# Moving loads of x, evictions and norm sums in the issue order of a two-branch decoder layer

### What is the reference?

```python
hn = rmsnorm(x, mix_norm_w)                      # x: (8, 4096, 1024) f32
aq, ak, av, ag, hq, hf, hi, hg = split(hn @ w_in)    # eight blocks of 512 columns
# attention branch: 8 heads of 64, partial rotary on aq, ak
attn = mixture over (window, dilation) in ((128, 1), (512, 4), (2048, 16))
       of causal dilated windows; outputs summed, divided by the summed denominators
# recurrence branch: 4 heads of 128, chunks of 64
f = lb + (1 - lb) * sigmoid(hf)
rec = hgrn2_chunked(silu(hq), 1 - f, hi, log(f))
y_attn = head_rmsnorm(attn) * silu(ag)
y_hgrn = head_rmsnorm(rec) * silu(hg)
out = rmsnorm(x + concat(y_attn, y_hgrn) @ w_out)
```

### What was edited?

The second step's rows of x are asked for before the first query stores, once the weights ak have landed, and not between the query and the key stores. GpSimd asks for the second half of the weights F only when the second tile of x is there, and for Q and the rest only when the fourth is. On VectorE a group's eviction comes ahead of the mask of its step and one unit earlier (ADD_LAG from LAG + 1 to LAG). The norm sums stand between the two products with V of a pair, and their lag and that of scale and gate grow by one unit. On ScalarE the reciprocal root stands ahead of the squares.

```diff
--- before.py
+++ after.py
@@ -375,6 +375,10 @@
                     e.wait_ge(s_RO, 2 * st + k + 1)
                     e.dma_start(out=rot_v[:, 8 * k:8 * k + 8, tsl], in_=t[:]).then_inc(s_roo, 16)
 
+            e.wait_ge(s_W["ak"], 32)
+            for j in H4:
+                e.wait_ge(s_hn, j + 1)
+                e.dma_start(out=xt[j][:], in_=x_v[1][:, j, :]).then_inc(s_xt[j], 16)
             for st in range(NST):
                 tsl = slice(st * 512, (st + 1) * 512)
                 if st:
@@ -383,10 +387,6 @@
                 for c in H4:
                     e.wait_ge(s_qst, 4 * st + c + 1)
                     e.dma_start(out=qk_d[c][:, tsl], in_=qst[c % 2][:]).then_inc(s_qo[c % 2], 16)
-                if st == 0:
-                    for j in H4:
-                        e.wait_ge(s_hn, j + 1)
-                        e.dma_start(out=xt[j][:], in_=x_v[1][:, j, :]).then_inc(s_xt[j], 16)
                 for c in H4:
                     e.wait_ge(s_kst, 4 * st + c + 1)
                     e.dma_start(out=qk_d[4 + c][:, tsl], in_=kst[c % 2][:]).then_inc(s_ko[c % 2], 16)
@@ -1016,8 +1016,13 @@
                 e.wait_ge(s_rab, n + 4)
                 e.tensor_tensor(out=RO2[:], in0=ra, in1=rb, op=ALU.add).then_inc(s_RO, 1)
 
-            for k in KINDS:
+
+            for n, k in enumerate(KINDS):
                 for m in range(2):
+                    if (n, m) == (0, 1):
+                        e.wait_ge(s_xt[1], 16)
+                    if n == 1 and m == 0:
+                        e.wait_ge(s_xt[3], 16)
                     e.dma_start(out=W[k][:, 4 * m:4 * m + 4, :], in_=win_v[:, 4 * m:4 * m + 4, WCOL[k]:WCOL[k] + 512]).then_inc(s_W[k], 16)
             for n, (t, val) in enumerate(((stC, 0.0), (attm[0], 0.0), (attm[1], 0.0), (vst[0], 1.0), (vst[1], 1.0))):
                 if n == 4:
@@ -1184,7 +1189,7 @@
             prob_prev[g] = seen.get(prob(g).name)
             seen[prob(g).name] = g
 
-        ADD_LAG, SQ_LAG, SUM_LAG, Y_LAG = LAG + 1, LAG + 2, LAG + 3, LAG + 5
+        ADD_LAG, SQ_LAG, SUM_LAG, Y_LAG = LAG, LAG + 2, LAG + 4, LAG + 6
         NSTEP = NU + Y_LAG + 1
 
         def sums_at(step, lag):
@@ -1329,8 +1334,9 @@
                 for g in (step - LAG, step - LAG + 1):
                     if 0 <= g < NU and has_values(g):
                         values(g)
-                for n in pair_sums_at(step, SUM_LAG):
-                    norm_sums(n)
+                    if g == step - LAG:
+                        for n in pair_sums_at(step, SUM_LAG):
+                            norm_sums(n)
             e.wait_ge(s_LNRb, NSUM)
             e.nop().then_inc(s_end["pe"], 1)
 
@@ -1365,10 +1371,10 @@
             for step in range(0, NSTEP, 2):
                 for g in pair(step):
                     unit(g)
+                for n in pair_sums_at(step, SUM_LAG):
+                    rsqrt(n)
                 for n in pair_sums_at(step, SQ_LAG):
                     squares(n)
-                for n in pair_sums_at(step, SUM_LAG):
-                    rsqrt(n)
             e.wait_ge(s_Rrb, NSUM)
             e.nop().then_inc(s_end["act"], 1)
 
@@ -1429,11 +1435,11 @@
                 e.tensor_copy(out=WO[:, m, :], in_=wso[:]).then_inc(s_WO, 1)
 
             for step in range(NSTEP):
-                if step < NU and units[step][1] == "a":
-                    mask(step)
                 g = step - ADD_LAG
                 if g in closes:
                     evict(g)
+                if step < NU and units[step][1] == "a":
+                    mask(step)
                 for n in sums_at(step, Y_LAG):
                     scale(n)
                     gate(n)
```

### Where does the old version spend its time?

One profiled execution on the slowest core, in us unless ns is written; L12 is line 12 of the kernel. 1 busy time (PEld: TensorE's weight loads), 2 busy tenths in 40 slices (PEclk: granted clock), 3 DMA queues, 4 the chain that ended last, 5 costly groups with the idle time before them and its releaser, 6 DMA issues.

```text
span 1057.5 us, 20279 instructions; the slowest of 8 cores (1044.6 to 1057.5 us)
## 1 busy us (share of the span) xinstructions
PE 895.9 (85%) x5721; PEld 483.8 (46%) x5792; DVE 594.9 (56%) x888; ACT 620.6 (59%) x992; POOL 423.2 (40%) x518
## 2 busy tenths in 40 slices
PE   0794989989899899998997887887788988789996
PEld 0342445445444454444543455554555655533442
DVE  2364455476464755646525358656657467556666
ACT  1352556456555674655744477877677877734443
POOL 5032245545246453563524554665173462600000
PEclk9997899999999999999999968978888989989999
DMA  9982423415234142241225474458465270069988
GB/s 190 160 149 94 137 64 105 111 41 156 50 105 111 36 142 60 76 137 41 70 54 143 123 180 115 126 145 185 139 153 153 78 185 22 15 245 291 298 293 302
DMA packets 126651, 139.56 MB, mean 132 GB/s; under 512 B 67152, under 2 KB 108752, under 8 KB 126032
## 3 DMA queue, kind: packets, MB, share of 16 engines
q1 hardware_dynamic: 111424, 126.33, 41.0%
q0 software_dynamic: 8448, 8.39, 5.7%
q10 hardware_dynamic: 6672, 3.54, 1.3%
HBM read 104.42 MB, written 42.21 MB: 139 GB/s over the span
## 4 chain that ended last, share of the span: by engine, by line
PE 49%; DVE 14%; DMA 12%; issue 11%; ACT 10%; SPq 2%; ACTq 1%; DVEq 1%; POOL 0%; POOLq 0%
PE pp L456 23%; PE pp L454 7%; PE pO L1315 5%; PE psc L1296 4%; DMA zt<-x 3%; ACT P L1342 3%; DVE CUM L847 3%; DVE acc L1400 2%; DMA yhl<-yh_scr 2%; DMA mnw_sb<-mnw 2%; PE pc L1522 2%; PE pc L1524 2%; ACT Pa L1342 2%; PE ptr L465 2%; DMA wso<-w_out 1%
## 5 line engine op out<-in xcount | busy, mean ns | idle before, releaser
L1342 ACT ACTIVATE P<-psc 128x1024 bf16<-128x1024 f32 (+2 forms) x128 | 115.2, 952 | 29.2 <-PE psc L1296 29.0
L1296 PE MATMUL psc<-qTb,kTb 64*128 64x128 bf16 (+1 forms) x936 | 111.5, 365 | 23.3 <-ACT P L1342 12.5
L1468 POOL TENSOR_SCALAR_AFFINE_SELECT P<-P 128x512 bf16<-128x512 bf16 x128 | 90.5, 709 | 86.8 <-ACT P L1342 86.8
L992 POOL TENSOR_TENSOR qdec<-QS,E 128x512 bf16<-128x512 f32 x32 | 47.7, 1490 | 160.4 <-ACT E L685 137.5
L1315 PE MATMUL pO<-P,V 128*128 128x128 bf16 (+1 forms) x752 | 104.1, 319 | 0.0
L1315 PEld LDWEIGHTS pO<-P,V 128*128 128x128 bf16 x752 | 83.2, 133 | 19.9 <-issue 17.2
L839 DVE CAST Vt<-pp 128x512 bf16<-128x512 f32 x32 | 22.0, 687 | 116.1 <-PE pp L454 116.1
L984 POOL TENSOR_SCALAR stB<-stS,gt 128x128 bf16<-128x128 f32 x96 | 56.3, 602 | 75.7 <-DVE stS L901 75.7
L1296 PEld LDWEIGHTS psc<-qTb,kTb 64*128 64x128 bf16 x936 | 52.7, 124 | 70.9 <-issue 58.4
L1000 POOL TENSOR_TENSOR yh<-Y,SG 128x512 bf16<-128x512 f32 x32 | 48.6, 1529 | 75.1 <-ACT SG L618 68.3
L1522 PE MATMUL pc<-WO,yT 128*128 128x512 bf16 x250 | 67.3, 390 | 11.5 <-DMA yhl<-yh_scr 11.3
(11 more groups left out here) (138 smaller groups left out, 1824.3 us busy)
## 6 DMA issues: line engine op xcount, KB each, us to landing
xt<-x SPq DMA_DIRECT2D x32, 512.0 KB, 5.3
zt<-x SPq DMA_DIRECT2D x32, 512.0 KB, 8.2
out<-zt SPq DMA_DIRECT2D x32, 512.0 KB, 5.9
V<-v_scr SPq DMA_DIRECT2D x14, 768.0 KB, 8.2
v_scr<-vst SPq DMA_DIRECT2D x32, 192.0 KB, 2.0
qk_scr<-qst SPq DMA_DIRECT2D x32, 128.0 KB, 1.9
qk_scr<-kst SPq DMA_DIRECT2D x32, 128.0 KB, 1.9
yh_scr<-yh SPq DMA_DIRECT2D x32, 128.0 KB, 2.5
```

Of the source, the lines that this page charges most:

```text
L1296: ins = e.matmul(out=t[:, hh, col:col + w], lhsT=kTb[s % 2][hp, ks], rhs=qTb[s % 2][hp, qs], start=True, stop=True)
L1342: e.activation(out=cols_of(prob(g)[:], g), in_=cols_of(psc[ring_of_unit[g] % 2][:], g), func=AF.Exp, scale=0.125).then_inc(s_exp, 1)
L1468: ins = e.affine_select(out=same, in_=same, pattern=[[0, 2], [0, 2], [1, 128]], compare_op=ALU.is_ge, fill=0.0, base=0, channel_multiplier=-1)
```

### What were the times without the change?

| what | value |
|---|---|
| median time of three runs | 1061.46 us |
| profiled execution: its time, span of its slowest core | 1059.08 us, 1057.5 us |
| TensorE (PE) busy | 895.9 us, 85% |
| ScalarE (ACT) busy | 620.6 us, 59% |
| VectorE (DVE) busy | 594.9 us, 56% |
| GpSimd (POOL) busy | 423.2 us, 40% |
| attention, 600 to 900 us: PE busy | 245.2 us |
| mean granted TensorE clock, core 2 | 0.935 |

### What was predicted before the run?

TensorE was taken to bound the projection stage, and a chain of hand-overs attention, with neither TensorE nor ScalarE full. About -13 us at the start and 4 us off attention gave 1045 us, 8 times in 10 between 1036 and 1055.

### What happened to the run time?

Change in run time: -1.0%.

The changed kernel takes 1047.03 us (median of four runs, 1046.57 to 1056.01) where the kernel before took 1060.62 us in the same comparison: a ratio of 0.9898, 95% interval 0.9856 to 0.994. The profiled execution took 1046.57 us, with a span of 1045.0 us on core 7.

A forecast was written before the change was run, and what follows sets the result against it.

The forecast's parts named there:

- the last stage: The kernel's final stage: forecast as unchanged.
- The term for attention: Attention: earlier evictions ahead of the mask and earlier norm sums shorten three overlapping waits, 4 us of 47.6 gained.
- The term for the start: Projection start: earlier norm gains 8 us, key-store stall removed 10.5 us, 5 us given back; about -13 us.
- the norm gains mnw: Start: holding back three quarters of F and Q weights brings mnw, and the norm and transposes behind, 7 to 8 us earlier.
- the held-back weights: Start: F and Q weights should still arrive in time; the slow case had their products starved by 8 us.
- the stall behind the x tiles: Start: key stores behind the second stage's 2 MB of x idle ScalarE and TensorE; removing this gains about 10.5 us.
- 4 to 6 us more of waiting: Start: x tiles ahead of the first query store, sharing engines with three more weight blocks, give back this much.
- The swap on ScalarE: Attention, ScalarE: does nothing, since squares and rsqrt never fall in one pair of units.
- The norm sums between the products: Attention: sums ahead of the second product shorten ScalarE's 12.4 us wait for them, within the 4 us counted.
- The other side: Start and attention: query stores take the whole stall, F and Q starve, late masks starve values: 1066 us; slower 0.03.

### Why the prediction's number was right and its reasons mostly were not

The time was forecast at 1045 us, faster by 16; it is 1047.03 us, faster by 13.6 going by the medians and by 10.8 going by the ratio of 0.9898. The sum behind it was -13 us at the start and -4 in attention. Measured, as the mean of eight cores: attention starts 1.3 us earlier, takes 12.9 us less, and the last stage takes 2.1 us more. Two wrong terms made a right total, by luck.

**The main cause: on VectorE, evictions ahead of masks.** With that order alone (the eviction ahead of its own step's mask, nothing else moved) the kernel took 1051.45 us against 1061.9, and attention 294.1 us against 305.3: 11.2 us of the whole change's 12.9. In the kernel before, VectorE reached a mask whose exp was not there yet and waited, with a finished group behind it in its queue: at the start of a stretch it idled 3.47 us, the eviction started 3.9 us after its group was complete, and the square of that group kept ScalarE waiting, and with it every exp behind. ScalarE's waits for evicted groups were 19.4 us in attention, mean of eight cores; with the order alone they were 8.8, 10.6 us less, where attention lost 11.2. In the changed kernel the gain lies in the second half of the sequence, where a stretch has eight masks on VectorE and not four: from the last norm of one stretch to that of the next, core 7 took 40.9, 40.8 and 41.1 us before and 37.2, 37.4 and 37.3 after, while the sixteen norms of the first half spanned 133.6 us before and 136.4 after.

A rival is the granted clock, which was 0.86 from 610 to 890 us before, 0.90 with the order alone and 0.88 after (means of eight cores). It is not the main cause, since cores can be compared at the same clock. These lines are core 7 of before (303.5 us of attention) and core 1 of after (292.4), both at 0.87, and the other cores at 0.87 agree (302.9 to 306.0 before, 293.4 after). The columns are the busy time and instructions of TensorE, its weight loads, VectorE, ScalarE and GpSimd, then the clock, the DMA share and GB/s:

```profile
610.00:890.00 280.00, 228.22 (x1958) 152.90 (x1959) 180.24 (x192) 217.06 (x277) 141.29 (x216) 0.87 0.54 139
...
610.00:890.00 280.00, 237.07 (x2044) 153.68 (x2040) 199.66 (x201) 223.45 (x288) 152.40 (x229) 0.87 0.53 139
```

Of the order alone a part may be the clock: three of its cores at 0.88 took 292.1 to 298.2 us, and the one core of before at 0.88 took 303.3.

**The term for attention was mis-sized.** It took 4 us of 47.6 us of waits, on the ground that they overlap. Far more of them came back: with the order alone, 10.6 us less of ScalarE's wait for evictions went with 11.2 us less of attention. All exps pass through ScalarE in order, so a square that waits holds the exps behind it. This is no exchange rate, though: evictions ahead of masks and one unit earlier took 13.1 us off that wait and 7.6 off attention, and the whole change 9.0 and 12.9.

**The term for the start was wrong in kind, not only in size.** It had three parts. That the norm gains mnw land 7 to 8 us earlier: on core 2 they took 14.9 us where they had taken 19.87 and landed 4.7 us earlier, and the first projection started 4.5 us earlier (mean of eight cores); the held-back weights starved nothing (from the first F to the first ak projection 33.6 us before, 33.4 after). That the stall behind the x tiles goes away (10.5 us): it did, ScalarE's longest wait for a key store went from 11.60 us (core 2 before) to 2.58 (core 7 after). That 4 to 6 us more of waiting come back at the query stores: here was the step that failed, since 13.7 us came back. ScalarE's wait for a query store went from 3.30 us (core 2 before) to 16.96 (core 7 after), and TensorE stood 13.16 us. The 2 MB of x still stand ahead of a store in SyncE's queue, and they are asked for at 59 us, while three weight blocks are still under way. The store's tile was ready at 56.98 us, it was asked for at 62.32 and landed 15.21 us after that. With the two moves at the start alone, the kernel took 1063.64 us against 1062.05, and the ratio was 1.0007 (0.9986 to 1.0027). The Trainium skill, page "DMA: Bandwidth & Descriptors", section "Issuing engines are not separate DMA queues", says that transfers started by SyncE, ScalarE and GpSimd run on the same 16 engines and interleave. The trace agrees: from 50 to 73 us these engines were busy 8 tenths of the time or more, with weights of GpSimd's queue and with x and stores of SyncE's.

**The swap on ScalarE does nothing**, as forecast: the loops of before and after issue ScalarE's attention work in the same order, since squares and reciprocal roots never fall in one pair of units. No run undid the swap.

**The norm sums between the products were forecast as a gain and are none.** They do take away ScalarE's wait for the sums (14.7 us to 2.7 on core 7), but TensorE's wait for exps ahead of the sums grows by as much (12.7 to 23.1 us with that move alone). Alone the move made the kernel slower, 1.0033 (1.0015 to 1.0052). With the rest of the attention part in place it is worth nothing that can be told: 292.7 us of attention without it, 292.4 with it.

**One unit earlier is worth nothing without the later scale and gate.** Evictions ahead of masks and one unit earlier took 7.6 us off attention, the order alone 11.2. With scale and gate one step later, which puts them behind an eviction that they stood ahead of, the earlier evictions reached 12.6. The largest effect of where scale and gate stand was foreseen by nothing: early evictions with the sums between the products and scale and gate where they had been took 307.4 us of attention, and 292.4 with these one step later. The parts do not add up: -7.6, +3.9 and +3.6 make -0.1, and together they give -12.9. A wait that one part leaves decides what the next is worth.

**The other side** that was named, 1066 us through query stores, starved products and masks behind evictions, happened in its first part, the query stores, and was outweighed by attention. VectorE's masks did not starve the products; TensorE's only new wait for a mask, 8.8 us in all (mean of eight cores), was for GpSimd's.

What stays open: why scale and gate one step later are worth 15 us when the sums stand between the products and 5 us when they do not. The cores' spread and their granted clock (0.84 on a core with 312.5 us of attention, 0.89 on one with 299.5) go with it, but at the same clock most of the difference is left: at 0.87 a core of that kernel took 303.5 us, and those of the changed kernel took 292.4 and 293.4. Of the waits, TensorE's for the copies (17.3 us against 4.0) and those of ScalarE's exps for scores (31.2 against 23.7) differ most. Open too are the 2.1 us more of the last stage, which was forecast as unchanged, and whether a place for the x rows exists that stalls neither store, which was not tried.

### What carries over to other kernels?

On an engine with an in-order queue, put what is ready and awaited (here an eviction) ahead of what waits for a later unit; one swapped pair of lines was worth 0.9%. When a bulk load blocks a small store in one queue, moving it ahead of another small store can move the stall, as here: look at what is asked for right behind it at the new place. And time the parts of a reordering alone and in pairs, since their effects are not a sum.

### What did the runs show of the hardware that was not expected?

A 128 KB store behind 2 MB of x took 12.70 us to land with half of the last weight block under way and 15.21 us with three weight blocks under way; the median over all 32 query stores, and over all 32 key stores, is 1.8 to 1.9 us. After TensorE's 13.16 us of standing still (66.9 to 80.06 us), its next four transposes took 0.58 us, where the same four took 0.38 us after a wait of 1.38 us. The granted clock (third number from the right) goes with it: TensorE did nothing in the first two of these slices of core 7, and the clock fell from 1.00 (2.4 GHz) in the first to 0.50 (1.2 GHz) in the second; in the slice of 84 us, with TensorE at work again, it is back at 1.00.

```profile
68.00:69.00 1.00, 0.00 (x0) 0.00 (x0) 0.00 (x0) 0.00 (x0) 0.00 (x0) 1.00 1.05 290
70.00:71.00 1.00, 0.00 (x0) 0.00 (x0) 0.00 (x0) 0.00 (x0) 0.00 (x0) 0.50 0.86 244
84.00:85.00 1.00, 1.00 (x10) 0.53 (x8) 0.39 (x2) 0.60 (x1) 0.17 (x1) 1.00 0.26 61
```
